# Experts in blocks of 512 gate and 512 up columns; the last down weights of a stage in a buffer of their own

### What is the reference?

```python
D_MODEL, SEQ, D_FF, N_EXPERTS, TOP_K, D_FF_2 = 1024, 256, 3584, 8, 2, 2816

def swiglu(h, wg, wu, wd):
    return (jax.nn.silu(h @ wg) * (h @ wu)) @ wd

def moe_swiglu(h, router, wg, wu, wd):
    logits = (h @ router).astype(jnp.float32)
    top_vals, top_idx = lax.top_k(logits, TOP_K)
    gates = jax.nn.softmax(top_vals, axis=-1)
    gate_e = jnp.sum(jax.nn.one_hot(top_idx, N_EXPERTS, dtype=jnp.float32) * gates[..., None], axis=-2)
    out = jnp.zeros_like(h)
    for e in range(N_EXPERTS):
        out = out + gate_e[..., e:e + 1] * swiglu(h, wg[e], wu[e], wd[e])
    return out

def swiglu_2(x, w_in, w_out):
    gate, up = jnp.split(x @ w_in, 2, axis=-1)
    return (jax.nn.silu(gate) * up) @ w_out
```

### Which lines change?

In the branch that gathers tokens an expert goes in pairs of units: the first unit holds 512 gate columns, the second 512 up columns. A pair has one silu and one multiplication, each of 512 columns, and two turns and two groups of down products of 256 hidden columns ("parts"), which are issued in the next pair, one in each unit. A weight load of half a unit is one DMA instead of two. In the stages that drain, the last block's down weights are split into a buffer of their own (`down_home`: tiles that nothing else uses at that time) ahead of the last silu; the last turn lies between the down products of the two tiles of the block before, and the four products into an unused bank are gone. The last expert does the same with its last pair: the first part's weights have a buffer of their own, the second part's go to Bs. ff0c waits with its first down weights until the last expert's next-to-last down products are done.

The diff, cut: the other branch is changed alike, and the helpers not shown hold the same waits and operations as before.

```diff
                 return As[:, 1, h, :, :]
             return Bh[:, h, :, :] if n == 1 and name in ("out0", "out1", "wo") else ringH[:, h, :, :]
 
+        by_rows = lambda v: v.rearrange("p k n -> p (k n)").rearrange("p (q n) -> p q n", q=FB // P)
+
+        def down_home(p, b):
+
+            return by_rows(xs[:, 0, :, :] if p["name"] == "ff0x" else hTR[:, :, :]), by_rows(ringH[:, b % 2, :, :])
...
         selgT = ar(2560, TILES, P)
...
             ja += {"both": nb * tiles // 2, "act": nb * tiles}.get(by, 0)
             jd += {"both": nb * tiles // 2, "dve": nb * tiles}.get(by, 0)
 
-        def ffn(name, nb, times=1):
+        def ffn(name, nb, times=1, loads=2):
             nonlocal b, s, f, q, xc
-            ph[name] = dict(a=a, b=b, s=s, f=f, nb=nb, td=through, q=q, xc=xc)
+            ph[name] = dict(a=a, b=b, s=s, f=f, nb=nb, td=through, q=q, xc=xc, name=name)
             SPLIT.update((a + n, q + n) for n in range(nb * times))
...
         ada("ada1", 7, 9)
         proj("out1", 2, by="dve", split=True)
         ada("adar", 2, 16)
-        ffn("moe", NB1, NE)
+        ffn("moe", NB1, NE, loads=1)
         ffn("ff0c", NB2)
         ffn("ff0x", NB2)
         proj("kvc", 4, by="act")
...
                 nb = p["nb"]
 
                 def A(e, i, u):
-                    n, a0 = i * 2 + u, p["a"] + u
-                    g, up = wg(e), wu(e)
+                    a0 = p["a"] + u
                     for h in range(2):
                         if isinstance(e, int) and isinstance(i, int) and i == 0:
                             half_free(a0, h)
                         else:
                             sp.wait_ge(A_split, e * (2 * nb) + i * 4 + (2 * (p["q"] + u) - 3 + h))
                         sl = slice(4 * h, 4 * h + 4)
-                        sp.dma_start(ringA[:, a0 % 2, sl, 0:FB], w2d(g)[:, sl, bass.ds(n * FB, FB)]).then_inc(A_full[a0 % 2][h], 16)
-                        sp.dma_start(ringA[:, a0 % 2, sl, FB:BW], w2d(up)[:, sl, bass.ds(n * FB, FB)]).then_inc(A_full[a0 % 2][h], 16)
+                        sp.dma_start(ringA[:, a0 % 2, sl, :], w2d((wg, wu)[u](e))[:, sl, bass.ds(i * BW, BW)]).then_inc(A_full[a0 % 2][h], 16)
 
                 def B(e, i, u):
                     n, b0 = i * 2 + u, p["b"] + u
...
             one = lambda w: lambda e: w[bass.ds(e, 1), :, :].rearrange("o k n -> (o k) n")
             load_experts(ph["moe"], one(t["moe_w_gate"]), one(t["moe_w_up"]), one(t["moe_w_down"]))
             g0 = t["w_ff_in_2"][0:D, 0:FF2], t["w_ff_in_2"][0:D, FF2:2 * FF2], t["w_ff_out_2"][0:FF2, :]
-            load_ffn(ph["ff0c"], *g0)
+            load_ffn(ph["ff0c"], *g0, ring=(down_done, ph["ff0c"]["s"] - 2))
             load_ffn(ph["ff0x"], *g0)
             kvc = lambda n: load_A(ph["kvc"]["a"] + n, n % 2, t["w_in_2"], first=(5 if n < 2 else 4) * D)
...
                             m = tr(ps[:, 2 + tt, q * P:(q + 1) * P], hh[:, tt if T == 2 else u, q * P:(q + 1) * P], ident)
                         m.then_inc(tp_done, 2 // T)
 
-                def down(i, u):
+                def down(i, u, tts=range(T), weights=None):
                     first = isinstance(i, int) and i == 0 and u == 0
-                    for tt in range(T):
...
                         for q in range(2):
                             for n, (l, r) in enumerate(((0, 0), (0, 1), (1, 0))):
                                 for half in range(2):
-                                    m = mm(ps[:, 4 + 2 * tt + half, :], hds[:, buf, l, q, :], Bs[:, q, r, half * 512:(half + 1) * 512],
+                                    w = Bs[:, q, r, :] if weights is None else weights[r][:, q, :]
+                                    m = mm(ps[:, 4 + 2 * tt + half, :], hds[:, buf, l, q, :], w[:, half * 512:(half + 1) * 512],
                                            start=first and q == 0 and n == 0, stop=q == 1 and n == 2, skip_group_check=True)
                         m.then_inc(down_done, 2 // T)
 
...
                     if not lead:
                         turn(*prev)
                     gu(i, u, 1)
-                    if not lead:
+                    if last and drains:
+                        down(*prev, tts=(0,))
+                        turn(i, u)
+                        down(*prev, tts=(1,))
+                        down(i, u, weights=down_home(p, p["b"] + u))
+                    elif not lead:
                         down(*prev)
                     if after and isinstance(i, int):
                         after(2 * i + u)
-                    if last and drains:
-                        turn(i, u)
-                        idle_products(4)
-                        down(i, u)
...
 
             moe = ph["moe"]
+
+            def gate_or_up(e, i, u, h, T, lhs, ready, rows_split_):
+
+                for tt in range(T):
+                    bank = u if T == 1 else 2 * u + tt
+                    if h == 0:
+                        full, half = ffn_count(moe, 2, e, i - 1, 1, 1), ffn_count(moe, 2, e, i, 0, tt, 1)
+                        if T == 2 and u == 0 and started(half):
+                            pe.wait_ge(hdT_ready, half)
+                        if started(full):
+                            pe.wait_ge(h_ready if u else silu_done, full)
+                    if tt == 0:
+                        pe.wait_ge(A_split, e * (2 * NB1) + i * 4 + (2 * (moe["q"] + u) + h + 1))
+                        if isinstance(i, int) and i == 0 and u == 0:
+                            pe.wait_ge(rows_split_, ready + h)
+                    for k in range(4 * h, 4 * h + 4):
+                        for n, (l, r) in enumerate(((0, 0), (0, 1), (1, 0))):
+                            m = mm(ps[:, bank, :], lhs(l, tt, k), As[:, h, r, k % 4, :], start=k == 0 and n == 0, stop=k == KC - 1 and n == 2)
+                    if h == 1:
+                        m.then_inc(tile_done, 2 // T)
+                if h == 0:
+                    m.then_inc(A_lo_free, 1)
+
+            def turn_part(e, i, u, T, bank=2, follows=True):
+
+                for tt in range(T):
+                    pe.wait_ge(h_ready, ffn_count(moe, T, e, i, 1, tt))
+                    v = ffn_count(moe, T, e, i, u, tt, 1)
+                    if follows and started(v):
+                        pe.wait_ge(hdT_ready, v)
+                    for q in range(2):
+                        src = hh[:, u, q * P:(q + 1) * P] if T == 1 else hhW[:, tt, u * FB + q * P:u * FB + (q + 1) * P]
+                        m = tr(ps[:, bank if T == 1 else tt, q * P:(q + 1) * P], src, ident)
+                    m.then_inc(tp_done, 2 // T)
+
+            def down_part(e, i, u, T, weights=None, qs=range(2)):
+
+                first = isinstance(i, int) and i == 0 and u == 0
+                for tt in range(T):
+                    if first and tt == 0:
+                        pe.wait_ge(acc_free, e + moe["f"])
+                    pe.wait_ge(hdT_ready, ffn_count(moe, T, e, i, u, tt))
+                    if tt == 0:
+                        pe.wait_ge(B_low, e * NB1 + i * 2 + (moe["b"] + u + 1))
...
                         last.then_inc(selg_tp, 1)
                         if not final:
                             gather(e + 1)
-                feed(moe, lambda l, tt, k: xgs[:, l, k, :], 1, e, 2 * e + 1, xg_split, after, head=2, leads=first, drains=final)
+
+                def body(i, u, last):
+                    lead = first and isinstance(i, int) and i == 0
+                    gate_or_up(e, i, u, 0, 1, lambda l, tt, k: xgs[:, l, k, :], 2 * e + 1, xg_split)
+                    if not lead:
+                        turn_part(e, i - 1, u, 1)
+                    gate_or_up(e, i, u, 1, 1, lambda l, tt, k: xgs[:, l, k, :], 2 * e + 1, xg_split)
+                    if last and final:
+                        down_part(e, i - 1, u, 1, qs=(0,))
+                        turn_part(e, i, 0, 1)
+                        pe.wait_ge(selgT_ready, e + 1)
+                        turn_part(e, i, 1, 1, 3, False)
+                        down_part(e, i - 1, u, 1, qs=(1,))
+                        down_part(e, i, 0, 1, down_home(moe, moe["b"]))
+                        down_part(e, i, 1, 1)
+                    elif not lead:
+                        down_part(e, i - 1, u, 1)
+                    if isinstance(i, int):
+                        after(2 * i + u)
+                blocks(pe, NB1, body, 2)
 
             def spread_row(n, bank=1):
 
...
                         A_parts(p, e, *nxt, 0)
                     if last and split_rows:
                         split_rows(0)
+                    b0 = p["b"] + u
+                    if last and drains:
+                        act.wait_ge(B_full[b0 % 2], e * (8 * nb) + i * 16 + 16 * (b0 // 2 + 1))
+                        A(down_home(p, b0)[0], ringB[:, b0 % 2, :, :], ACT.Copy).then_inc(B_high, 1)
                     for tt in range(T):
                         act.wait_ge(tile_done, thru(p, T, e, i, u, tt))
```

(211 more changed lines are left out.)

24 lines of the change are left out of this document (20 added, 4 removed).

### What did one profiled run look like?

How to read it: one execution, slowest core, us unless ns; L and a number is a source line. 1 busy time by engine, 2 the same in 40 slices (tenths; PEclk the granted TensorE clock), 3 DMA queues, 4 the chain that set the end, 5 groups by cost and what they waited for, 6 DMA issues and landing times.

```text
span 2694.0 us, 34481 instructions
## 1 busy us (share of the span) xinstructions
PE 2573.2 (96%) x11981; PEld 2031.8 (75%) x11981; DVE 1820.4 (68%) x1810; ACT 1456.5 (54%) x1677; POOL 52.2 (2%) x40
## 2 busy tenths in 40 slices
PE   7899999878999999999999998999999999998998
PEld 6678887656878787878888886888884687776786
DVE  6454446548888988888888885545444475776544
ACT  4544434535677777777777675445333243466443
POOL 0000000015000000000000000000000000000000
PEclk9999999879999999999999999999999999998999
DMA  6865542659999999999999996555543344435551
GB/s 217 290 219 187 187 156 87 241 179 308 367 336 353 348 351 349 352 349 351 349 346 355 339 343 203 181 185 184 183 156 108 102 142 127 130 107 179 184 186 60
DMA packets 446014, 631.66 MB, mean 234 GB/s; under 512 B 17672, under 2 KB 345896, under 8 KB 445736
## 3 DMA queue, kind: packets, MB, share of 16 engines
q1 hardware_dynamic: 445064, 627.36, 69.5%
q0 software_dynamic: 864, 3.15, 0.3%
HBM read 629.40 MB, written 1.05 MB: 234 GB/s over the span
## 4 chain that ended last, share of the span: by engine, by line
PE 87%; DVE 6%; ACT 4%; issue 2%; DMA 1%; SPq 0%; DVEq 0%; ACTq 0%
PE ps L806 39%; PE ps L834 20%; PE ps L1188 6%; PE ps L740 5%; PE ps L1215 2%; PE ps L1120 2%; PE ps L819 2%; PE ps L930 1%; PE ps L871 1%; DVE As L2077 1%; PE ps L1179 1%; DVE ringL L2047 1%; PE ps L884 1%; ACT Bs L1545 1%; ACT As L1497 1%
## 5 line engine op out<-in xcount | busy, mean ns | idle before, releaser
L2077 DVE TENSOR_TENSOR As<-ringA,As 128x2048 fp32r<-128x2048 f32 x318 | 735.2, 2312 | 212.4 <-ACT As L1497 203.5
L806 PE MATMUL ps<-As,xgs 128*128 128x512 f32 x2688 | 666.1, 397 | 6.7 <-DVE As L2077 4.1
L1497 ACT ACTIVATE As<-ringA 128x2048 fp32r<-128x2048 f32 x318 | 608.0, 1912 | 22.7 <-DMA ringA<-in_dense_w_up 9.9
L834 PE MATMUL ps<-Bs,hds 128*128 128x512 f32 x2472 | 590.0, 391 | 12.3 <-DVE hds L2092 12.3
L806 PEld LDWEIGHTS ps<-As,xgs 128*128 128x128 f32 x2688 | 494.7, 188 | 117.5 <-issue 14.3
L834 PEld LDWEIGHTS ps<-Bs,hds 128*128 128x128 f32 x2472 | 464.1, 188 | 116.5 <-issue 9.2
L2114 DVE TENSOR_TENSOR Bs<-ringB,Bs 128x2048 fp32r<-128x2048 f32 x159 | 368.8, 2320 | 157.4 <-ACT Bs L1545 156.8
L1545 ACT ACTIVATE Bs<-ringB 128x2048 fp32r<-128x2048 f32 x159 | 304.9, 1918 | 215.6 <-PE ps L834 215.4
L806 PE MATMUL ps<-As,xs 128*128 128x512 f32 x1632 | 392.3, 397 | 10.8 <-DVE xs L2015 6.8
L806 PEld LDWEIGHTS ps<-As,xs 128*128 128x128 f32 x1632 | 306.3, 190 | 78.3 <-issue 7.6
L1518 ACT ACTIVATE hds<-ps 128x256 fp32r<-128x256 f32 x206 | 73.9, 383 | 317.5 <-PE ps L819 282.8
(11 more groups left out here) (349 smaller groups left out, 2632.4 us busy)
## 6 DMA issues: line engine op xcount, KB each, us to landing
ringA<-in_moe_w_gate SPq DMA_DIRECT2D x224, 512.0 KB, 4.5
ringA<-in_moe_w_up SPq DMA_DIRECT2D x224, 512.0 KB, 5.6
ringB<-in_moe_w_down SPq DMA_DIRECT2D x112, 1024.0 KB, 6.2
ringA<-in_w_ff_in SPq DMA_DIRECT2D x132, 512.0 KB, 4.7
ringA<-in_w_in SPq DMA_DIRECT2D x56, 1024.0 KB, 5.3
ringA<-in_w_ada SPq DMA_DIRECT2D x36, 1024.0 KB, 6.2
ringB<-in_w_ff_out SPq DMA_DIRECT2D x33, 1024.0 KB, 5.0
ringA<-in_dense_w_gate SPq DMA_DIRECT2D x28, 512.0 KB, 3.6
```

The lines of the kernel that those rows point to most:

```text
L806: m = mm(ps[:, bank, :], lhs(l, tt, k), As[:, h, r, k % 4, :], start=k == 0 and n == 0, stop=k == KC - 1 and n == 2)
L834: m = mm(ps[:, 4 + 2 * tt + half, :], hds[:, buf, l, q, :], Bs[:, q, r, half * 512:(half + 1) * 512], start=first and q == 0 and n == 0, s ...
L1497: A(As[:, h, 0, :, :], ringA[:, (p["a"] + u) % 2, 4 * h:4 * h + 4, :], ACT.Copy).then_inc(A_high, 1)
L2077: V.tensor_tensor(As[:, h, 1, :, :], ringA[:, (p["a"] + u) % 2, 4 * h:4 * h + 4, :], f32(As[:, h, 0, :, :]), ALU.subtract).then_inc(A_spli ...
```

### What were the times without the change?

| | |
|---|---|
| time, median of 3 runs | 2700.34 us (2695.68 to 3695.21) |
| the profiled execution: its own time / its span | 2695.8 us / 2694.0 us |
| mean granted clock, share of full speed | 0.975 |
| PE busy | 2573.2 us (96%) |
| PEld busy | 2031.8 us (75%) |
| DVE busy | 1820.4 us (68%) |
| ACT busy | 1456.5 us (54%) |
| POOL busy | 52.2 us (2%) |
| chain of waits, by engine | PE 87%, DVE 6%, ACT 4%, issue 2%, DMA 1% |
| DMA | 631.66 MB, mean 234 GB/s |

### What was expected?

TensorE was taken to bound the experts (299.25 and 299.75 of 300 us busy). Zero for the pairs, 14 us for three drains and about 2.5 us for the last expert gave some 16 us (0.6%): 2682 us, range 2664 to 2697.

### What happened to the run time?

Slower: a run takes 0.58% more time than it did.

The changed kernel takes 2713.98 us (median of 18 runs, 2702.75 to 2718.24) beside 2699.32 us for the kernel before: a ratio of 1.0058 with a 95% interval of 1.0048 to 1.0069. It is slower by about 16 us, where a gain of about that size was forecast. One run of the kernel before took 3695.21 us and is left out of the ratio. The profiled execution has a span of 2707.7 us, 13.7 us more than before.

What follows compares the result with a forecast made beforehand.

Steps and rivals of the forecast that it cites:

- I give the some 56 pairs of units a sum of zero.: In the experts: same TensorE matmuls and transposes, only engines on which TensorE does not wait are eased; 0 us.
- The strongest way to be slower: In the experts' pairs: weight split exposed to TensorE, 1.2 us in each of 56, about 2750 us; chance 0.04.
- The last expert's drain: End of the last expert: of 6.3 us in products into an unused bank and a wait, about 2.5 us goes.
- The drains of the three two-tile stages: Ends of dense stage, ff0x and ff1: TensorE's 4.7 us before the last down products goes, three times, 14 us.

### Why was the prediction wrong?

**The main cause.** The prediction was a gain of 16 us, and the kernel became 0.58% slower. The experts lost 26.7 us (1020.7 to 1047.4 us), because gate and up loads came to stand behind a wait for a split of down weights that the change had moved one unit later. SyncE issues loads in program order. The new pairs use, and so split, a part's down weights a unit later than the old blocks, but the order of the loads was kept, and each down load waits for such a split. SyncE waited 776.5 us ahead of down loads where it had waited 150.9, a slot that was free at 1102.03 us got its load at 1108.43, ScalarE waited for gate and up weights to land (43.0 and 14.1 us between 700 and 1600 us, none before) and TensorE's weight loads for their splits (17.3 us in 34 times there, none before). With the order of the loads alone changed, each down load one unit later, the kernel took 2683.32 us, 0.51% less than the kernel before, and the experts 1020.4 us. So it is the order of the loads that cost the time; this is shown, not argued.

The Trainium skill, page "DMA: Bandwidth & Descriptors", section "Anatomy of one DMA — SWDGE (gpsimd) path", says, in its account of DMAs that GpSimd issues, that DMA engines do not wait on semaphores and that any such wait takes place on the issuing sequencer before dispatch. The trace agrees for these loads, which SyncE issues: the gate load went out 1.16 us behind the down load whose wait had held SyncE (1107.27 and 1108.43 us), though nothing of its own was missing.

**The step that failed: "I give the some 56 pairs of units a sum of zero."** The argument was that TensorE's matmuls stay the same and only engines on which it does not wait change. The zero holds for the arithmetic, within some 3 us: with the loads reordered the experts take 1020.4 us, and the old experts take 1020.7 us in the kernel before and 1017.2 us in the kernel with the drains of the two-tile stages alone. It failed for the loads, which were counted only as merged DMAs. Up to the last up product the changed experts took 1023.6 us against 1008.5 (with one part of down products, 2.9 us, still to come in the new order), so the inside of the experts lost about 18 us. The weights of a half had landed 7.1 us (median) before ScalarE read them. The change used up all of it: loads went out 4.2 to 6.3 us after their slot was free, landed 8.4 us (gate) and 9.0 us (up) after their issue where they take 5.4 and 5.9 us with the loads reordered, and were there 0.15 us before they were read. What was to be asked is when each load is issued after the change, and what SyncE waits for ahead of it.

**The strongest way to be slower** was named as a weight split exposed to TensorE in each pair, 1.2 us in 56 pairs, some 2750 us. A split was exposed, but by the landing of the weights and not for want of time on VectorE, which is busy for less than before (255.74 of 300 us, against 266.64 and 265.60). It cost less, too: about 18 us over all the pairs, where 67 us were worked out.

**The last expert's drain: a gain of 2.5 us was estimated, and it lost about 8.6 us.** From the last up product to the last down product it takes 23.7 us against 12.2, of which 2.9 us are the part moved behind. The same order of loads did it: the first gate load of ff0c, the stage behind the experts, left behind the last down load, and the multiplication of the last pair stood on VectorE behind the split of what that gate load brings, so TensorE waited 9.9 us. With ff0c's first two units of gate and up weights issued ahead of the last down load, the ratio fell from 1.0058 to 1.0026. With all loads reordered the end takes 14.1 us, 11.2 without the moved part. The old end took 12.2 us in the kernel before and 11.1 us in the kernel with the drains of the two-tile stages alone, so no gain of the new last drain is shown, where 2.5 us were estimated.

**The drains of the three two-tile stages: 14 us were forecast, and this step held.** (With the 2.5 us of the last expert the terms make 16.5 us, which from 2700.34 us gives 2684 us and not the 2682 us that were named; nothing hangs on it.) In the kernel before, 4.9, 4.9 and 4.7 us lie between the two groups of last down products of the dense stage, ff0x and ff1 (410.83 less 405.95, 2025.71 less 2020.83, 2680.94 less 2676.23), and in the changed kernel only the turn does. Those drains alone in the kernel before gave 2684.92 us, 0.42% or about 11 us. Some of what is missing is seen where TensorE waits for normalised activations: 16.0 us with those drains alone and 15.5 us in the changed kernel, against 12.9 us before.

### What carries over to other kernels?

When a change moves the use of one operand later, follow it back to the queue that loads it: the buffer is freed later, the load's wait is met later, and every load behind it in that issuing order is late as well, whichever buffer it fills. Put the loads in the order in which their slots come free, and look at the waits of the issuing queue before and after. Where a profile shows TensorE busy at 99%, compare the number of matmuls in a fixed window.

### What was not expected of the hardware?

TensorE's wait of 9.9 us at the end of the last expert cost more than its length. TensorE ran at a granted clock of 1.00 up to 1631 us, and at 0.50 (1.2 of 2.4 GHz) right after the wait, from 1642 to 1647 us; with the loads reordered the wait was 1.13 us and the clock stayed at 1.00, also after a later wait of 2.69 us. The windows of the changed kernel, then of the kernel with the loads reordered:

```profile
1620.00:1631.00 11.00, 11.00 (x51) 8.98 (x50) 8.91 (x6) 6.98 (x7) 0.00 (x0) 1.00 0.48 161
1631.00:1642.00 11.00, 1.55 (x7) 0.94 (x5) 2.50 (x2) 3.34 (x2) 0.00 (x0) 0.78 1.05 352
1642.00:1647.00 5.00, 3.67 (x10) 2.57 (x10) 4.88 (x4) 3.31 (x5) 0.00 (x0) 0.50 0.85 269
```

```profile
1617.00:1622.00 5.00, 2.05 (x10) 1.44 (x10) 5.00 (x5) 2.90 (x4) 0.00 (x0) 1.00 0.35 143
```

Six down products took 2.91 us at the lower clock, in the changed kernel, and 1.64 us at the higher, with the loads reordered:

```profile
1643.21 2.91 PE L921 MATMUL ps<-Bs,hds 128*128 128x512 f32 x6
```

A shorter wait was followed by a fall too: with only the order at the end changed, the waits were 1.92 and 2.90 us, and the clock was 1.00 between them and 0.58 from 1643 to 1646 us. These rows do not settle what makes the clock fall. The Trainium skill, page "TensorE: Matmul & The Clock Gate", section "Part 1: The HAM clock gate (the "warmup" mystery)", names the same two levels, 1.2 GHz when idle and 2.4 GHz when busy. The trace agrees with both: 1.00 where TensorE was busy for 11.00 of 11 us, and 0.50 behind a stretch in which it was busy for 1.55 of 11 us.
